# Eight cores, one hybrid decoder layer: a fourth place for u_b weights, x in eight blocks, gate products a tile step later

## The chip, the cores and the metric

The kernel runs as one program on the 8 cores of one Trainium2 chip. Each core has TensorE (PE in the profile), VectorE (DVE), ScalarE (ACT), GpSimd (POOL) and SyncE (SP), and moves data with 16 DMA engines. The metric is the device time of one execution in microseconds, that of the slowest core. Lower is better.

## The reference

One layer works on a prompt of 512 tokens and on 8 sampled sequences of 8 new tokens. All inputs are float32 and D is 2048.

```
proj = x @ w_in                       # D x 10240, cut into u_a, gate_a, u_b, gate_b, m_a, m_b
# branch a, pooling over windows of 2, 4, 8, 16 tokens
diff = pooled(u_a) - u_a;  y_a = (diff @ pool_w) * pool_scale * silu(gate_a)
# branch b, a gated linear recurrence over time, 16 channel blocks of 128
xc = conv4(u_b)
r, i = sigmoid(xc @ lru_wa + ba), sigmoid(xc @ lru_wx + bx)
a = exp(-8 * r * softplus(-L));  b = sqrt(1 - a*a) * i * xc;  h = scan(a, b)
y_b = h * silu(gate_b)
merged = sigmoid(m_a + b0) * (y_a @ w_proj_a) + sigmoid(m_b + b1) * (y_b @ w_proj_b)
y = layernorm(2**0.25 * x + merged @ w_out)
```

The outputs are y for all tokens and the last rows of u_a, u_b and h as states.

## The kernel before, in words

There are two roles. Cores 0 to 6 run the long one: each owns 64 prompt tokens, and since the recurrence needs the past, it computes u_b and the recurrence for 512 tokens, the 448 before its own too. Core 7 runs the short one: 64 prompt tokens and the 64 sampled ones. Each core reads all weights, so each moves some 138 MB.

Work on TensorE is of two sorts. **u_b** is made channel tile by channel tile, 16 tiles, channels on partitions and 512 tokens as columns. A tile has 8 ticks of 2 blocks of 128 rows of the weight. In the long role every operand is split into a high and a low fp32r part and multiplied three times (lines 531 to 533). A tile's weights are 2 blocks of 512 KB. **Rows** are the other products, with the core's own tokens as the stationary operand and 512 weight columns streamed. One row is one block of 512 KB, and there are 208 rows (line 66). In the long role a row of 64 tokens uses both halves of the array at once (line 588); the 16 rows of u_a have 80 tokens and do not (line 583). The last 64 rows are proj_b (32) and out (32).

`Plan` writes the order out by hand: it lays down the 8 ticks of a u_b tile and, in the long role, one batch of rows after each tile; the short role has two half batches. `LEFT` sets how many rows stay behind the last tile. `gates(n)` are the products with the two recurrence weight blocks of tile n (lines 543 to 545); before, they stand at the end of the ticks of tile n + 1. `follow` hangs the tasks of the other engines behind steps of TensorE: copy of u_b out of PSUM (`copy_ub`), convolution (`conv`), its split in high and low (`conv_split`), the activations and the scan. Each engine runs its tasks strictly in this order.

Weights land in a ring `raw` of 20 places of 512 KB. In the long role 3 are for u_b and 17 for rows; after the last tile 12 more places (`tail_raw`) come free, 8 of them when the first half of the last tile is used. `sync_program` on SP issues all weight loads in the order of use, one queue, and each waits until the place that it takes has been used (lines 473 to 484). A wait for a u_b place therefore holds back the rows behind it. x comes as four pieces of the core's own tokens (`x_own`) and eight of the older ones (`x_hist`). The merge biases are spread over 128 partitions (line 490). The split of weights is made by ScalarE (high part, line 662) and VectorE (low part, line 810).

## Time and profile before

| what | value |
|---|---|
| device time, 3 runs | 472.82 us median (472.76 to 473.91) |
| the profiled execution | 474.74 us, span of its slowest core 472.9 us |
| spans of the long cores 0 to 6 | 466.8 to 472.9 us |
| span of the short core 7 | 466.1 us |
| TensorE busy on core 0 | 429.0 us, 91% |
| data moved on core 0 | 138.06 MB, 292 GB/s over the span |

A span goes from the first to the last instruction of a core. In the tables of stretches a busy time is given for each engine, then the granted clock of TensorE (1.00 is 2.4 GHz, 0.50 is 1.2 GHz), the mean busy share of the 16 DMA engines, and what they moved in GB/s.

### The profile page before, as it was taken

The numbers are of one execution on the slowest core, as the hardware profiler recorded it, in microseconds if no ns is written. First come the engines' busy times: TensorE is split into PE (matmuls) and PEld (weight loads), VectorE is DVE, ScalarE is ACT, GpSimd is POOL, SyncE is SP. The second block draws the span as 40 slices with busy tenths as digits, with TensorE's granted clock in tenths as the row PEclk, the third lists the DMA queues.
The fourth block names the chain that finished last, engine by engine and source line by source line (L and its number), as shares of the span: only waits on it lengthen the run. The fifth ranks groups of instructions, "written<-read, shape, count | busy, mean of one in ns | idle before, by whom it ended". The sixth has DMA issues, their size and how long they took to land.

```text
span 472.9 us, 5093 instructions; the slowest of 8 cores (466.1 to 472.9 us)
## 1 busy us (share of the span) xinstructions
PE 429.0 (91%) x1780; PEld 237.7 (50%) x1780; DVE 242.5 (51%) x373; ACT 183.3 (39%) x248; POOL 29.5 (6%) x60
## 2 busy tenths in 40 slices
PE   6879999999999999999999999999999995895650
PEld 2647365384848483746565564748374722231100
DVE  2645164081837446636645765546564568622124
ACT  3630254212653625544636273563446265210000
POOL 0010101001000000010000001010101000010002
PEclk9888999999999999999999999999999999798995
DMA  7999999939698999999989899999999999999942
GB/s 185 322 330 322 325 325 326 315 117 307 223 301 285 286 316 264 328 334 325 328 254 329 274 322 334 293 302 301 347 298 304 336 340 318 304 319 314 316 161 49
DMA packets 41043, 138.06 MB, mean 292 GB/s; under 512 B 4851, under 2 KB 7651, under 8 KB 40690
## 3 DMA queue, kind: packets, MB, share of 16 engines
q1 hardware_dynamic: 37762, 132.66, 87.4%
q10 hardware_dynamic: 2912, 3.32, 2.4%
q0 software_dynamic: 336, 1.67, 1.4%
q8 instruction: 17, 0.28, 0.2%
q14 instruction: 16, 0.13, 0.1%
HBM read 137.01 MB, written 0.62 MB: 291 GB/s over the span
## 4 chain that ended last, share of the span: by engine, by line
PE 76%; DMA 13%; DVE 4%; SPq 2%; ACT 2%; issue 1%; POOL 0%; DVEq 0%; ACTq 0%
PE ps L588 28%; PE ps L531 13%; PE ps L532 12%; PE ps L533 12%; PE ps L583 6%; DMA sb_all_raw<-row_w 5%; DMA sb_long_tail_raw<-row_w 4%; DMA sb_all_raw<-ub_w 4%; PE ps L544 1%; PE ps L543 1%; PE ps L545 1%; SPq L480 1%; DVE sb_long_z L1068 1%; DVE sb_long_z L1067 1%; PE ps L598 1%
## 5 line engine op out<-in xcount | busy, mean ns | idle before, releaser
L531 PE MATMUL ps<-sb_long_x_s,sb_long_hi 128*128 128x512 f32 x256 | 105.6, 412 | 8.4 <-DVE sb_long_x_s L810 5.8
L532 PE MATMUL ps<-sb_long_x_s,sb_long_hi 128*128 128x512 f32 x256 | 102.8, 402 | 0.0
L533 PE MATMUL ps<-sb_long_x_s,sb_long_lo 128*128 128x512 f32 x256 | 102.7, 401 | 0.0
L588 PE MATMUL ps<-sb_all_raw,sb_long_x_own 128*64 128x512 f32 x448 | 100.3, 595 | 0.0
L810 DVE TENSOR_TENSOR sb_long_lo<-sb_all_raw,sb_long_hi 128x1024 fp32r<-128x1024 f32 x32 | 39.1, 1222 | 90.4 <-ACT sb_long_hi L662 90.4
L531 PEld LDWEIGHTS ps<-sb_long_x_s,sb_long_hi 128*128 128x128 f32 x256 | 49.2, 192 | 32.3 <-issue 9.2
L662 ACT ACTIVATE sb_long_hi<-sb_all_raw 128x1024 fp32r<-128x1024 f32 x32 | 33.8, 1057 | 72.9 <-DMA sb_all_raw<-ub_w 72.9
L588 PEld LDWEIGHTS ps<-sb_all_raw,sb_long_x_own 128*64 128x64 f32 x448 | 31.6, 137 | 58.9 <-issue 58.5
L533 PEld LDWEIGHTS ps<-sb_long_x_s,sb_long_lo 128*128 128x128 f32 x256 | 49.1, 192 | 12.0
L532 PEld LDWEIGHTS ps<-sb_long_x_s,sb_long_hi 128*128 128x128 f32 x256 | 49.3, 193 | 11.6 <-issue 0.5
L724 ACT ACTIVATE sb_long_low<-ps 64x512 f32<-64x512 f32 x22 | 13.1, 594 | 79.5 <-PE ps L588 79.4
L859 DVE SCALAR_TENSOR_TENSOR sb_long_conv_x<-sb_long_conv_ext,sb_long_params,sb_long_conv_x 128x512 f32<-128x512 f32 x48 | 36.1, 752 | 1.7
L1075 POOL TENSOR_TENSOR sb_long_small_lo<-sb_long_small_raw,sb_long_small_hi 128x256 fp32r<-128x256 f32 x16 | 17.3, 1079 | 269.8 <-ACT sb_long_small_hi L678 269.8
L974 DVE TENSOR_TENSOR sb_long_val<-ps,sb_long_low 64x512 f32<-64x512 f32 x18 | 12.3, 682 | 35.9 <-ACT sb_long_low L724 35.8
L583 PE MATMUL ps<-sb_all_raw,sb_long_x_own 128*80 128x512 f32 x64 | 27.9, 594 | 0.0
L588 PE MATMUL ps<-sb_all_raw,sb_long_m_s 128*64 128x512 f32 x80 | 20.1, 639 | 6.3 <-DMA sb_all_raw<-row_w 6.2
L696 ACT ACTIVATE sb_long_conv_x_hi<-sb_long_conv_x 128x512 fp32r<-128x512 f32 x16 | 10.1, 631 | 37.2 <-DVE sb_long_conv_x L859 37.2
L678 ACT ACTIVATE sb_long_small_hi<-sb_long_small_raw 128x256 fp32r<-128x256 f32 x16 | 6.6, 411 | 37.4 <-PE ps L545 37.4
L935 DVE SCALAR_TENSOR_TENSOR sb_long_val<-sb_long_z,ps 64x512 f32<-64x512 f32 x4 | 2.7, 679 | 35.1 <-PE ps L588 35.1
L716 ACT ACT_TABLE_LOAD x16 | 20.5, 1283 | 0.3
L915 DVE TENSOR_TENSOR_SCAN sb_long_root<-sb_long_decay,sb_long_gx 128x512 f32<-128x512 f32 x16 | 20.0, 1249 | 0.5
L588 PE MATMUL ps<-sb_all_raw,sb_long_yb_s 128*64 128x512 f32 x88 | 19.5, 594 | 0.0
(107 smaller groups left out, 417.6 us busy)
## 6 DMA issues: line engine op xcount, KB each, us to landing
sb_all_raw<-row_w SPq DMA_DIRECT2D x186, 512.0 KB, 12.2
sb_all_raw<-ub_w SPq DMA_DIRECT2D x32, 512.0 KB, 11.0
sb_long_tail_raw<-row_w SPq DMA_DIRECT2D x22, 512.0 KB, 18.9
sb_all_raw<-long_x_hist SPq DMA_DIRECT2D x8, 432.0 KB, 10.7
sb_long_small_raw<-lru_w ACTq DMA_DIRECT2D x16, 128.0 KB, 7.3
sb_long_bias<-b_merge SPq DMA_DIRECT2D x8, 256.0 KB, 12.7
sb_long_pool_w<-pool_w ACTq DMA_DIRECT2D x1, 1024.0 KB, 11.6
sb_long_x_own<-long_x_own SPq DMA_DIRECT2D x4, 160.0 KB, 9.5
```

Source lines behind the costliest of these rows:

```text
L531: pe.matmul(out, hi, b.x_s[:, k, 0:r.u], start=k == 0, stop=False)
L532: pe.matmul(out, hi, b.x_s[:, k, r.u:], start=False, stop=False)
L533: ins = pe.matmul(out, lo, b.x_s[:, k, 0:r.u], start=False, stop=k == DT - 1)
L583: ins = pe.matmul(bank[0:r.xo], b.x_own[:, k, :], w, start=first and a == 0, stop=last and a == 1)
L588: ins = pe.matmul(out, x, w, start=begin, stop=end)
L662: act.activation(dst, src, ACT.Copy).then_inc(s.hi_ready, 1)
L716: act.activation(b.root[:, :], b.half[:, :], ACT.Sqrt, scale=0.25).then_inc(s.root_ready, 1)
L724: act.activation(b.low[:, :], ps[OWN:P, BANK_ROW[u % 2], :], ACT.Copy).then_inc(s.row_low, 1)
L810: dve.tensor_tensor(dst, src, f32(hi), ALU.subtract).then_inc(s.dve_lo, 1)
L859: ins = dve.scalar_tensor_tensor(out=b.conv_x[:, :], in0=b.conv_ext[:, k:k + X], scalar=col(CONV_W + k * DT), in1=b.conv_x[:, :], op0=ALU. ...
L915: dve.tensor_tensor_scan(b.root[:, :], b.decay[:, :], b.gx[:, :], 0.0, ALU.mult, ALU.add).then_inc(s.h_ready, 1)
L1075: pool.tensor_tensor(b.small_lo[:, :], b.small_raw[:, :], f32(b.small_hi[:, :]), ALU.subtract).then_inc(s.small_lo, 1)
```

## The change

1. In both roles u_b has 4 places instead of 3, and rows have one less (16 in the long role, 14 in the short one).
2. Long role: x is loaded as 8 whole blocks of 512 KB that hold older and own tokens. GpSimd copies the own part into `x_own` (8 new copies, line 1169 of the new kernel), and a place of x is free only after that copy. The parameters, the first recurrence weights and `keep` are issued by SP behind the third x block instead of by ScalarE.
3. Long role: `gates(n)` stand behind the second tick of tile n + 1 instead of behind the eighth (for tile 0: the fourth, for tile 15: after six rows). The tasks on the other engines move with them (`WITH_N`, `FIRST_TILE`).
4. Long role: 54 rows are left behind the last tile instead of 59, the order of the units is another (`LONG_UNITS`: gate_b 0 and 1 ahead of u_a), and the second parts of proj_b are taken in pairs of panels.
5. Short role: `gates(n)` stand behind the half batch of rows at that tick instead of ahead of it, and the load and split of the recurrence weights come some ticks later.
6. The bias is spread over the 64 partitions that are read (long) or 96 (short) instead of 128.

```diff
-UB_RAW, UB_HI, AHEAD = 3, 2, 6
+UB_RAW, UB_HI, AHEAD = 4, 2, 6
...
+GATES_AT = {(1, 3): 0} | {(n + 1, 1): n for n in range(1, DT - 1)}
+WITH_N = {"small_hi": -3, "small_load": -1, "copy_ub": 0, "conv": 0.12, "conv_split": 0.36, "gate_tanh": 2, "decay_parts": 2, "gated": 2, "less": 3, "root": 3,
+          "decay": 4, "drive": 4, "scan": 5, "y_b": 6}
...
+LAST_BURST = 6
+LONG_LEFT = 3
+LONG_TAIL = {1: 2, 2: 2, 3: 2, 4: 2}
...
-        ticks, blocks = DT * UB_TICKS - ROWS_FROM, sum(s[0] == "row" for s in self.todo) - LEFT
+        ticks, blocks = DT * UB_TICKS - ROWS_FROM, sum(s[0] == "row" for s in self.todo) - (LONG_LEFT if edges else LEFT)
...
                 self.step(("u_b", n, t))
-                if n and t == GATES:
+                if edges and (n, t) in GATES_AT:
+                    self.step(("gates", GATES_AT[n, t]))
...
+                if n and t == GATES and not edges:
                     self.step(("gates", n - 1))
...
+    def mark(self, tick):
+
+        self.marks.append((tick, len(self.steps) - 1))
+
+    def reached(self, tick):
+
+        return max(i for at, i in self.marks if at <= tick + 1e-6)
+
+    def pair_last(self):
+
+        last = [s for s in self.todo if s[0] == "row" and self.units[s[1]][::2] == ("proj_b", 1)]
+        order = sorted(last, key=lambda s: (s[3] // 2, s[4], s[3]))
+        first = self.todo.index(last[0])
+        self.todo[first:first + len(last)] = order
...
-LONG = Role("long", SEQ - OWN, HIST + 1, 0, True, False, (), 0, 17, 12, UB_TICKS)
-SHORT = Role("short", 0, 0, 8, False, True, ON_X, 7, 15, 3, UB_TICKS // 2)
+LONG = Role("long", SEQ - OWN, HIST + 1, 0, True, False, (), 0, 16, 12, UB_TICKS)
+SHORT = Role("short", 0, 0, 8, False, True, ON_X, 7, 14, 3, UB_TICKS // 2)
...
+            sp.wait_ge(s.x_kept, plan.blocks[before][1] + 1)
...
+            sp.dma_start(raw, io[r.name + "_x"][which[0]]).then_inc(landed[plan.raw[j]], 16)
+            if which[0] == HEAD_LOADS:
+                sp.dma_start(b.params[:, :], io["params"]).then_inc(s.params_landed, 16)
+                sp.dma_start(b.small_raw[:, :], io["lru_w"][0]).then_inc(s.small_landed, 16)
+                sp.dma_start(b.keep[:, :], io[r.name + "_keep"]).then_inc(s.keep_landed, 16)
...
-                sp.dma_start(b.bias[:, m % 2, :], io["b_merge"][m].partition_broadcast(P)).then_inc(s.bias_landed, 16)
+                lanes = slice(OWN, P) if r.halves else slice(0, r.tok)
+                sp.dma_start(b.bias[lanes, m % 2, :], io["b_merge"][m].partition_broadcast(lanes.stop - lanes.start)).then_inc(s.bias_landed, 16)
...
+    for part in range(X_PARTS if r.older else 0):
+        j = plan.at["block", "x", part]
+        pool.wait_ge(landed[plan.raw[j]], 16 * plan.raw_count[j])
+        pool.tensor_copy(b.x_own[:, part * X_K:(part + 1) * X_K, :], x_block(raw_block(b, plan, j))[:, :, r.older:]).then_inc(s.x_kept, 1)
```

Three pieces of the order show what moves. On SP, long role, these are the loads from the batch behind tile 12 to those behind the last tile. Before (`row_w` are rows, `ub_w` is u_b):

```order
L490 DMA sb_long_bias<-b_merge 128x512
L484 DMA sb_all_raw<-row_w 128x1024 x4
L482 DMA sb_all_raw<-ub_w 128x1024 x2
L484 DMA sb_all_raw<-row_w 128x1024 x4
L490 DMA sb_long_bias<-b_merge 128x512
L484 DMA sb_all_raw<-row_w 128x1024 x6
L482 DMA sb_all_raw<-ub_w 128x1024 x2
L484 DMA sb_all_raw<-row_w 128x1024 x17
L484 DMA sb_long_tail_raw<-row_w 128x1024 x12
```

Now:

```order
L536 DMA sb_long_bias<-b_merge 64x512
L529 DMA sb_all_raw<-row_w 128x1024 x8
L536 DMA sb_long_bias<-b_merge 64x512
L527 DMA sb_all_raw<-ub_w 128x1024 x2
L529 DMA sb_all_raw<-row_w 128x1024 x11
L527 DMA sb_all_raw<-ub_w 128x1024 x2
L529 DMA sb_all_raw<-row_w 128x1024 x16
L529 DMA sb_long_tail_raw<-row_w 128x1024 x12
```

Ahead of the last two u_b blocks stand 11 rows instead of 10, behind them 54 instead of 59, and the last biases come earlier.

On ScalarE, long role, around the recurrence of tile 13: `conv_ext` is the copy of a u_b tile out of PSUM, `r_tanh` to `root` are the activations behind the gates, `conv_x_hi` is the split that the next gates need. Before:

```order
L703 ACTIVATE sb_long_r_tanh<-ps,sb_long_bias_ri 128x512
L704 ACTIVATE sb_long_i_tanh<-ps,sb_long_bias_ri 128x512
L686 ACTIVATE sb_long_conv_ext<-ps 128x512
L713 ACTIVATE sb_long_decay<-sb_long_r_tanh,sb_long_neg_c 128x512
L714 ACTIVATE sb_long_half<-sb_long_r_tanh,sb_long_pos_c 128x512
L716 ACT_TABLE_LOAD
L716 ACTIVATE sb_long_root<-sb_long_half 128x512
L724 ACTIVATE sb_long_low<-ps 64x512
L696 ACTIVATE sb_long_conv_x_hi<-sb_long_conv_x 128x512
```

Now:

```order
L748 ACTIVATE sb_long_r_tanh<-ps,sb_long_bias_ri 128x512
L749 ACTIVATE sb_long_i_tanh<-ps,sb_long_bias_ri 128x512
L758 ACTIVATE sb_long_decay<-sb_long_r_tanh,sb_long_neg_c 128x512
L759 ACTIVATE sb_long_half<-sb_long_r_tanh,sb_long_pos_c 128x512
L761 ACT_TABLE_LOAD
L761 ACTIVATE sb_long_root<-sb_long_half 128x512
L723 ACTIVATE sb_long_small_hi<-sb_long_small_raw 128x256
L731 ACTIVATE sb_long_conv_ext<-ps 128x512
L769 ACTIVATE sb_long_low<-ps 64x512
L741 ACTIVATE sb_long_conv_x_hi<-sb_long_conv_x 128x512
```

The recurrence of a tile is now through before the next tile is copied out; before, the two were interleaved.

On TensorE, short role, the gates of tile 1: lines 519 and 565 are u_b, 577 to 579 and 624 to 626 are split rows, 543 to 545 and 588 to 590 the gates. Before:

```order
L519 MATMUL ps<-sb_short_x_own,sb_all_raw 128x128 x8
L543 MATMUL ps<-sb_short_conv_x_hi,sb_short_small_hi 128x152
L544 MATMUL ps<-sb_short_conv_x_lo,sb_short_small_hi 128x152
L545 MATMUL ps<-sb_short_conv_x_hi,sb_short_small_lo 128x152
...
L577 MATMUL ps<-sb_short_hi,sb_short_x_s 128x512
L578 MATMUL ps<-sb_short_hi,sb_short_x_s 128x512
```

Now:

```order
L625 MATMUL ps<-sb_short_hi,sb_short_x_s 128x512
L626 MATMUL ps<-sb_short_lo,sb_short_x_s 128x512
L588 MATMUL ps<-sb_short_conv_x_hi,sb_short_small_hi 128x152
L589 MATMUL ps<-sb_short_conv_x_lo,sb_short_small_hi 128x152
L590 MATMUL ps<-sb_short_conv_x_hi,sb_short_small_lo 128x152
...
L565 MATMUL ps<-sb_short_x_own,sb_all_raw 128x128 x8
```

The five rows of the half batch have moved from behind the gates to ahead of them.

## Rows read from the trace of the kernel before

**Rows 1.** Spans and mean granted TensorE clock, by core

```profile
core 0: 472.9 us, clock 0.964
core 7: 466.1 us, clock 0.955
```

**Rows 2.** Busy time by stretch, core 0: us, engines, PEclk, DMA share, GB/s

```profile
0.00:12.00 12.00, 7.31 (x12) 2.98 (x12) 2.94 (x5) 4.20 (x6) 0.20 (x4) 1.00 0.73 187
96.00:108.00 12.00, 12.00 (x60) 9.92 (x60) 9.24 (x14) 2.00 (x3) 0.70 (x2) 1.00 0.48 144
384.00:396.00 12.00, 9.76 (x46) 3.69 (x44) 11.15 (x19) 9.93 (x15) 0.47 (x2) 1.00 1.01 333
```

**Rows 3.** The same by 4 us, core 0, late middle and tail

```profile
348.00:352.00 4.00, 4.00 (x19) 3.23 (x18) 1.44 (x3) 0.60 (x2) 0.00 (x0) 1.00 0.83 271
424.00:428.00 4.00, 2.57 (x12) 0.57 (x8) 2.05 (x3) 0.59 (x1) 0.00 (x0) 1.00 1.03 239
```

**Rows 4.** Waits of SP's queue, core 0: us in total, times, longest

```profile
SPq L482 <- PE ps L533: 153.2, 15, 15.0
```

**Rows 5.** SP's queue in order of time, core 0: start, us with waits, issues

```profile
336.38 11.75 SPq L482 DMA_DIRECT2D sb_all_raw<-ub_w  x2
348.18 17.14 SPq L484 DMA_DIRECT2D sb_all_raw<-row_w  x17
369.34 14.59 SPq L484 DMA_DIRECT2D sb_long_tail_raw<-row_w  x12
383.97 34.64 SPq L484 DMA_DIRECT2D sb_all_raw<-row_w  x20
418.65 20.52 SPq L484 DMA_DIRECT2D sb_long_tail_raw<-row_w  x10
```

**Rows 6.** The chain that ended last, core 0: start, us, what

```profile
108.44 9.59 PE ps L588 x44
...
341.98 0.43 PE ps L531
354.77 8.73 PE ps L588 x40
363.51 0.43 PE ps L531
...
437.79 18.48 DMA sb_long_tail_raw<-row_w
456.40 1.09 PE ps L588 x4
```

**Rows 7.** A wait of TensorE in the head, core 0

```profile
PE ps L531 <- DVE sb_long_lo L810: 2.7, 1, 2.7
```

**Rows 8.** Groups of the convolution, core 0: busy us, mean ns, idle before

```profile
L859 DVE SCALAR_TENSOR_TENSOR sb_long_conv_x<-sb_long_conv_ext,sb_long_params,sb_long_conv_x 128x512 f32<-128x512 f32 x48 | 36.1, 752 | 1.7
L696 ACT ACTIVATE sb_long_conv_x_hi<-sb_long_conv_x 128x512 fp32r<-128x512 f32 x16 | 10.1, 631 | 37.2 <-DVE sb_long_conv_x L859 37.2
```

**Rows 9.** VectorE and GpSimd in order of time, core 0: start, us

```profile
31.96 1.23 DVE L810 TENSOR_TENSOR sb_long_lo<-sb_all_raw,sb_long_hi 128x1024 fp32r<-128x1024 f32 x1 [5.64 <-ACT sb_long_hi L662]
...
32.34 1.43 POOL L1075 TENSOR_TENSOR sb_long_small_lo<-sb_long_small_raw,sb_long_small_hi 128x256 fp32r<-128x256 f32 x1 [31.89 <-ACT sb_long_small_hi L678]
107.30 0.73 POOL L1075 TENSOR_TENSOR sb_long_small_lo<-sb_long_small_raw,sb_long_small_hi 128x256 fp32r<-128x256 f32 x1 [25.68 <-ACT sb_long_small_hi L678]
```

**Rows 10.** Busy time by stretch, core 7, columns as in rows 2

```profile
48.00:60.00 12.00, 1.87 (x8) 1.78 (x8) 7.40 (x9) 4.72 (x7) 0.00 (x0) 0.54 0.98 321
348.00:360.00 12.00, 12.00 (x46) 6.73 (x45) 3.69 (x10) 1.57 (x2) 0.98 (x3) 1.00 0.34 122
```

**Rows 11.** Waits of TensorE ahead of the gates, core 7

```profile
PE ps L543 <- DVE sb_short_conv_x_lo L868: 25.3, 9, 12.0
```

**Rows 12.** The chain that ended last, core 7

```profile
405.41 48.08 PE ps L588 x112
```

More of the change, by code:

```diff
@@ L217, in ranks @@
         ub, rows = list(range(UB_RAW)), list(range(UB_RAW, self.r.ring))
-        raw, before = self.places(("u_b", "row", "x_hist"), {"u_b": ub, "row": rows, "x_hist": rows})
+        raw, before = self.places(("u_b", "row", "x"), {"u_b": ub, "row": rows, "x": rows})
         *_, half, last_ub = (j for j, b in enumerate(self.blocks) if b[0] == "u_b")
@@ L432, in lo_block, with x_block @@
     return b.lo[:, plan.raw[j], :]
-def own_piece(block):
-    each = HIST_PARTS // OWN_PARTS
-    return block[1] // each if block[0] == "x_hist" and block[1] % each == 0 else None
+def x_block(raw):
+    return raw.rearrange("p (k n) -> p k n", k=X_K)
 def own_tiles(part):
@@ L452 @@
 BIAS_WITH = 6
+HEAD_LOADS = 2
 def sync_program(sp, nc, r, b, plan, s, io, landed):
```

133 lines of the change are left out of this document (74 added, 59 removed).

## The prediction

> **What bounds the kernel now.** I read the spans by core first. Core 0 sets the time with 472.9 us, the short core 7 ends at 466.1 [rows 1]. So two programs must be followed: seven cores with the long role, and one with the short role only 6.8 us behind.
>
> Next the busy shares by stretch. On core 0 the DMA share is 0.73 in the first 12 us, near 1 in most of the middle, 0.48 between 96 and 108, and 1.01 in the tail, where TensorE has only 9.76 of 12 us to do [rows 2]. In the middle it is the other way round: TensorE is busy 12.00 of 12 us. The long role has two regimes: TensorE sets the pace up to the last u_b tiles, the transfers set it from there to the end.
>
> Where one passes into the other is read from SP's queue. SP waits 153.2 us for u_b places, 15 times, up to 15.0 us at a time [rows 4]. All loads go through this one queue, so rows for which a place is free wait behind a u_b block. The last such wait ends at 336.38 + 11.75 = 348.13 us, in the middle of tile 14 [rows 5], and there the DMA share is 0.83 for the last time [rows 3]. From 348.9 (348 plus what the queue still held, about 0.8 us) the transfers run without a gap until the last block lands at 437.79 + 18.48 = 456.27 [rows 6]. TensorE then has 1.09 us to do, and the norm and the stores fill the rest to 472.9: 16.6 us behind the last landing. This tail is the same in both kernels.
>
> **The price of a block.** Behind 348.13 go 17 + 12 + 20 + 10 = 59 rows [rows 5], the last u_b block, and three loads of GpSimd (x rows, gamma, beta, 512 KB each): 63 blocks in 456.3 - 348.9 = 107.4 us, or 1.70 us each. That takes in the three on 64 partitions, which run slower: 239 GB/s at a share of 1.03 [rows 3].
>
> **The price of TensorE's work.** 44 matmul records, 11 rows, take 9.59 us, 0.87 us a row [rows 6]. From 341.98 to 363.51 a tile with its gates and ten rows takes 21.5 us [rows 6]. A row costs the transfers 1.70 and TensorE 0.87, so rows left for the tail are paid by the transfers.
>
> **Fewer rows behind the last tile, and a fourth u_b place.** These belong together: what counts is how many blocks are still to come at the last moment at which SP is held back.
> With 4 places a u_b block waits for the block two tiles before it, which is used when its turn comes; what holds SP now is the ring of 16 row places. It is full at the latest when TensorE starts a batch: 11 rows of this batch, 5 of the next, and both u_b blocks between. The last such moment is the start of the batch ahead of the last tile. It is at 354.77 before [rows 6]. Now 4 more rows lie ahead of it, one of them in the head (below), so 3 to 4 times 0.87 later: 357.4 to 358.3, I take 357.9. The gates on the way are as many as before, 14.
> Then come 65 rows (11 + 54), less 16 that are there: 49, and the three of GpSimd: 52. The first place is freed one row later and the load needs a moment to start; from 354.77 to a first free place before is 0.87 us, and I allow 1.6. The last block lands at 357.9 + 1.6 + 52 x 1.70 = 447.9. Before it was 456.3: **8.4 us less**. Of these the five rows bring 5 x 1.70 less 3.1 of TensorE's time, 5.4, and the places the other 3.0.
> The transfers must be able to be that far ahead. They idle now wherever the places are full, 0.52 x 12 = 6.2 us in one stretch alone [rows 2]; the three blocks of lead cost 3 x 1.70 = 5.1 once. From one tile to the next they need 2 + 10.7 blocks of about 1.65, 21.0 us with the small loads, against 22.6 of TensorE (245.5 us over the 11 tiles from 108.44 + 9.59 = 118.03 to 363.51 [rows 6], plus a third of a row). That leaves a slack, and the lead stays. If they were never ahead, only the 5.4 would be left. At the other end, if the start of the last batch moves by no more than 2.6 and nothing is lost at the first place, it is 10.5.
>
> **The tail on TensorE.** Tile 15 starts at 363.51 before [rows 6]. Now it starts at 357.9 + 11 x 0.87 = 367.5 and ends, with the gates of tile 14 inside, 12.8 later, near 380.3. 54 rows take 47 us, so TensorE alone would be through at about 428 plus its waits, 20 us ahead of the transfers. The longer recurrence of the last tile lies in this cover: its gates now wait for the copy (under 0.75), four taps of up to 752 ns, 631 ns of split and one more of VectorE, some 5 us, against six rows, 5.2 us [rows 8]. If that cover were gone, up to 2 us would show. I take none.
>
> **Gates at the second tick.** They issue the same six matmuls. Their inputs were needed 20 us after the end of the tile, now 11 rows and 2 ticks after it, 9.6 + 2.8 = 12.4 us. The chain copy, taps, split is 5 us [rows 8]. I count nothing; behind the gates on TensorE are u_b and rows, and everything else is behind TensorE. The bounds are 0 and, with every tile late by 2 us, 15 x 2 = 30.
>
> **The head.** x as 8 whole blocks moves the same bytes in larger pieces. One row more is ahead of the second tile's weights (1.70 later). In the first 12 us only 187 GB/s pass at a share of 0.73 [rows 2]; whole blocks may win back as much, 0.27 x 12 = 3.2 at the most. TensorE waits 2.7 us for that tile now [rows 7] and does the extra row meanwhile. I take zero for both, with -3 and +3 as ends. The parameters land later, but are read only behind the fourth step.
> GpSimd gets 8 copies. Its product over 256 columns takes 0.73 us alone and 1.43 when it starts 0.4 us behind a split of VectorE, whose own 1.23 does not change [rows 9]: who starts second waits. A copy of 160 columns is put between 0 and 0.73. It starts at the landing, VectorE's split only behind ScalarE's, so most copies are over by then. Behind the splits of the head VectorE stands idle for 5.64 us up to 31.96 [rows 9], a cover for all but 0.2 of 8 x 0.73 = 5.8.
> The Trainium skill says this in "SBUF — State Buffer", section "Who interferes with whom": a VectorE instruction with two SBUF inputs and a GpSimd instruction that reads SBUF exclude each other, and the first holds the port to its end. The trace agrees for the case that GpSimd is second. By that rule the opposite case exists too, and would cost VectorE the length of each copy.
>
> **Bias on 64 partitions.** Half the bytes, 8 x 128 KB, worth 2 blocks or 3.4 us of transfer at most. It all lies in the middle, where transfers are ahead and only fill gaps. I count 0, with 0 and 1 as ends.
> The 64-partition loads of rows 3 move 239 GB/s at a full share, a quarter below the 333 of rows 2. The Trainium skill has a rule against halving: in "SBUF — State Buffer", section "Door 1: The DMA port swizzle", 64 adjacent partitions reach only half of the DMA ports. By that rule the saving would be nothing, by bytes 3.4 us; the sum is the same.
>
> **The short core.** It must get out of the way. TensorE waits 25.3 us in front of gates, once 12.0 [rows 11], and has 1.87 of 12 us to do between 48 and 60 [rows 10]. At 348 to 360 the DMA share is 0.34: the ring is full, so TensorE sets its end, and its last 48.08 us of rows are without a gap [rows 12]. A tile of the long role, 48 products and 6 of gates, takes from 341.98 to 354.77, 0.24 each [rows 6]; a split row is six of them, 1.4. With five rows moved ahead of the gates, 7 us of work fill each wait. Of nine waits 12.0 shrinks to about 4, the other eight, 13.3 in all, vanish. That is up to 21 us; transfers with a share near 1 up to 348 take some back. Half of it, 10, I expect: a span near 456. ScalarE now waits for the gates just issued instead of long finished ones; it has six blocks of lead for that. One row place less costs it at most 1.70.
>
> **Sum.** Span of core 0: 472.9 - 8.4 = 464.5. The profiled execution has 474.74, so 466.3 in its terms. The three timed runs have a median of 472.82, 1.9 lower; I predict in their terms: 472.82 - 8.4 = 464.4. A measurement here can tell 0.3% from no change, 1.4 us.
>
> **The rivals.**
> Only the rows count. SP is held as before, by biases that wait for a merge unit or by lower rates. Then 472.82 - 5.4 = 467.4. For it: the ring has 20 places as before. Against: rows 4 name u_b, not rows, as what SP waits for longest.
> The short core takes over. If moving the gates changes nothing there, its span of 466.1 stands, 6.8 below that of core 0: 472.82 - 6.8 = 466.0. Against it are rows 11.
> The head gains too: whole blocks arrive so much sooner that the wait of 2.7 us before the second tile goes [rows 7], and everything behind it comes earlier: 461.7. For it: the head share of 0.73. Against it: one more row stands ahead of those weights.
> Slower: the recurrence is too late for gates at the second tick. ScalarE and VectorE take their tasks strictly in order, and a wait of one for a sum or a landing delays the split. TensorE stands then in every tile, and transfers with it. At 8.4 / 15 = 0.56 us a tile the gain is gone; at 1.5 us the time is 472.82 - 8.4 + 22 = 486. Against it are 7 us of slack.
> The change doesn't do what it says: the last gap of the transfers stays at 348, by a wait I overlook, and the later TensorE eats the five rows: 472.8.
>
> **How the numbers follow.** Forecast 0.54, between 462 and 467. Only rows 0.14, short core 0.09, head 0.10, slower 0.08, nothing 0.05. Range 459.5 to 470: it leaves out the last two and the edges. Faster by over 1.4 us: 0.54 + 0.14 + 0.09 + 0.10 = 0.87. Same 0.05, slower 0.08.
>
> **What would show it.** SP's waits for u_b places fall from 153 us to a few tens, those for row places grow. DMA shares stay near 1 up to about 120 us instead of falling at 96. The last row block lands near 448 on core 0 and TensorE's last row follows it. On core 7 the wait of 12 us in front of the first gates is gone. Wrong is the prediction if TensorE waits in front of gates on the long cores, if core 7 is the slowest, or if TensorE, not a landing, releases the last rows.

## The result and the profile after

| | time | ratio to before |
|---|---|---|
| before, beside it | 472.86 us median (472.76 to 473.91) | |
| after | 479.47 us median (478.95 to 482.37, 4 runs) | 1.0141, 95% interval 1.0113 to 1.0169 |
| forecast | 464.4 us, range 459.5 to 470 | 0.982 |

The change makes the kernel 6.6 us slower. The forecast was 15 us too low, of the wrong sign, and the time lies outside the range. One profiled execution of each is compared below: 474.74 us before, 479.04 after. The spans by core of the kernel after (span, mean granted clock; before: [rows 1]):

```profile
core 0: 474.4 us, clock 0.961
core 1: 477.1 us, clock 0.964
...
core 6: 468.7 us, clock 0.965
core 7: 451.8 us, clock 0.961
```

All long cores are slower by 1 to 7 us and the short core is 14 us faster. So the loss is in the long role. I stay on core 0, which the forecast was worked out on; its own span grows by only 1.5 us, that of core 4 by 7.0.

First the stretches of 12 us, kernel after, core 0 (columns as in [rows 2]):

```profile
12.00:24.00 12.00, 10.04 (x36) 7.02 (x36) 8.54 (x8) 7.42 (x7) 4.72 (x6) 0.89 1.00 336
36.00:48.00 12.00, 10.00 (x36) 7.56 (x36) 8.20 (x23) 4.37 (x7) 0.19 (x1) 0.86 0.99 321
60.00:72.00 12.00, 3.98 (x12) 3.22 (x13) 7.61 (x12) 3.49 (x4) 0.42 (x1) 0.60 1.00 345
96.00:108.00 12.00, 12.00 (x46) 8.16 (x45) 3.20 (x4) 4.36 (x6) 0.00 (x0) 1.00 0.90 298
108.00:120.00 12.00, 12.00 (x46) 6.53 (x45) 9.04 (x14) 4.95 (x7) 1.10 (x3) 1.00 0.25 78
360.00:372.00 12.00, 12.00 (x54) 7.96 (x54) 8.11 (x12) 8.06 (x11) 1.11 (x3) 1.00 0.96 320
```

Between 60 and 72 us TensorE works 3.98 of 12 us, at a mean granted clock of 0.60. In the kernel before it is busy 12.00 of 12 from 36 us on. In the kernel after it is so from 72 us to 396. The transfers run at a share of 1.00 through that hole, so they don't cause it by being idle. They pay for it later: at 108 to 120 their share is 0.25, because the ring is full and TensorE is late in emptying it (SyncE's queue takes 29.8 us for the ten rows that it issues from 92.5 on). Part of this dip is not new: before, the share was 0.48 at 96 to 108 and 0.66 at 120 to 132.

What ended the hole is in TensorE's timeline (start, duration, line, operation, and in brackets the idle time before it and what ended that), kernel after, core 0:

```profile
32.69 0.50 PE L576 MATMUL ps<-sb_long_x_s,sb_long_hi 128*128 128x512 f32 x1 [2.54 <-DVE sb_long_lo L853]
...
40.55 0.50 PE L588 MATMUL ps<-sb_long_conv_x_hi,sb_long_small_hi 128*128 128x512 f32 x1 [2.00 <-DVE sb_long_conv_x_lo L911]
...
59.32 0.40 PE L578 MATMUL ps<-sb_long_x_s,sb_long_lo 128*128 128x512 f32 x1
68.02 0.66 PE L680 MATMUL ps<-sb_long_ident,sb_long_gate_tok 64*128 64x64 f32 x4 [8.30 <-DVE sb_long_gate_tok L1029]
68.60 0.79 PE L576 MATMUL ps<-sb_long_x_s,sb_long_hi 128*128 128x512 f32 x1
69.19 0.63 PE L577 MATMUL ps<-sb_long_x_s,sb_long_hi 128*128 128x512 f32 x1
```

There are two new waits. One is 2.00 us in front of the gates of tile 0, which the change moved up to the fourth tick of tile 1 (1.8 and 2.0 us on cores 1 and 6, 0.3 to 0.4 on the others). The other is **8.30 us in front of L680, the turn of the first gate_b unit**. A turn is a transposition on TensorE, here of the silu of gate_b. The change puts it directly behind the first tick of tile 2 (the line `if edges and (n, t) == (2, 0): self.turn_due(True)` in the diff). On cores 1 to 5 the wait is 8.1 to 9.6 us, on core 6 it is 6.5. Behind it the matmuls start 0.43 us apart (69.19, 69.62) instead of 0.23.

Why is the silu that the turn needs so late? ScalarE of the kernel after, core 0:

```profile
49.35 0.63 ACT L761 ACTIVATE sb_long_root<-sb_long_half 128x512 f32<-128x512 f32 x1
54.39 1.06 ACT L707 ACTIVATE sb_long_hi<-sb_all_raw 128x1024 fp32r<-128x1024 f32 x1 [4.41 <-DMA sb_all_raw<-ub_w]
55.36 0.40 ACT L723 ACTIVATE sb_long_small_hi<-sb_long_small_raw 128x256 fp32r<-128x256 f32 x1
57.32 0.36 ACTq L717 DMA_DIRECT2D sb_long_small_raw<-lru_w  x1
57.81 0.60 ACT L731 ACTIVATE sb_long_conv_ext<-ps 128x512 f32<-128x512 f32 x1 [2.05 <-POOL sb_long_small_lo L1118]
...
65.23 1.28 ACT L788 ACT_TABLE_LOAD   x1
66.52 0.63 ACT L788 ACTIVATE sb_long_gate_tok<-sb_long_val 64x512 f32<-64x512 f32 x1
```

and VectorE of the same core:

```profile
46.67 0.69 DVE L918 SCALAR_TENSOR_TENSOR sb_long_gx<-sb_long_i_tanh,sb_long_conv_x 128x512 f32<-128x512 f32 x1 [1.40 <-ACT sb_long_i_tanh L749]
55.48 1.23 DVE L853 TENSOR_TENSOR sb_long_lo<-sb_all_raw,sb_long_hi 128x1024 fp32r<-128x1024 f32 x1 [8.12 <-ACT sb_long_hi L707]
56.62 1.21 DVE L923 SCALAR_TENSOR_TENSOR sb_long_decay<-sb_long_decay,sb_long_half 128x512 f32<-128x512 f32 x1
...
60.06 1.22 DVE L958 TENSOR_TENSOR_SCAN sb_long_root<-sb_long_decay,sb_long_gx 128x512 f32<-128x512 f32 x1
61.20 0.52 DVE L899 TENSOR_SCALAR sb_long_conv_x<-sb_long_conv_ext,sb_long_params 128x512 f32<-128x512 f32 x1
...
67.18 0.68 DVE L1029 SCALAR_TENSOR_TENSOR sb_long_gate_tok<-sb_long_gate_tok,sb_long_val 64x512 f32<-64x512 f32 x1 [1.25 <-ACT sb_long_gate_tok L788]
```

Both engines take their tasks in one fixed order. VectorE is through at 47.36 and idle for 8.12 us, because the next task in its order is the split of the first block of tile 2, and that block lands at 54.4. Work that was ready stands behind it: the recurrence of tile 0 (root is there at 49.98), and the copy of tile 1 on ScalarE, ready when TensorE ends tile 1 at 49.3 but made at 57.81. (After the landing ScalarE waits 2.05 us more, for GpSimd's split of the small weights, which stands behind the same landing.) Then all of it runs after the landing, one thing behind the other: recurrence up to 61.2, convolution, sum, table load, tanh, silu. The last step of the silu (L1029) starts at 67.18, 12.8 us after the landing. The split of this block, with a wait for its landing, stood in the kernel before too. Its VectorE and its TensorE, core 0:

```profile
56.51 1.23 DVE L810 TENSOR_TENSOR sb_long_lo<-sb_all_raw,sb_long_hi 128x1024 fp32r<-128x1024 f32 x1 [14.44 <-ACT sb_long_hi L662]
```

```profile
76.33 0.46 PE L633 MATMUL ps<-sb_long_ident,sb_long_gate_tok 64*128 64x64 f32 x4
```

VectorE stood idle there for 14.44 us, but TensorE wanted the silu only at 76.33.

Now the tail. The chain of waits of the kernel after, core 0 (start, duration, what; before: [rows 6]):

```profile
30.29 24.08 DMA sb_all_raw<-ub_w
...
346.39 9.59 PE ps L635 x44
368.78 9.59 PE ps L635 x44
...
440.94 16.77 DMA sb_long_tail_raw<-row_w
457.85 1.09 PE ps L635 x4
```

The batch of rows ahead of the last tile starts at 368.78 instead of the forecast 357.9: **10.9 us late**. From there the last block lands after 88.9 us, at 457.71. The forecast was 447.9 - 357.9 = 90.0 for this stretch. And from the landing to the end are 16.7 us, as before. So the tail does what the forecast said, from a start that is 10.9 us late.

SyncE's queue (kernel after, core 0: engine, line, what was waited for, us, times, longest; L527 issues u_b blocks, L529 rows):

```profile
SPq L529 <- PE ps L635: 228.4, 114, 16.7
SPq L529 <- PE ps L630: 34.2, 16, 15.4
...
SPq L527 <- PE ps L635: 9.3, 15, 1.4
```

The waits for u_b places are down from 153.2 us [rows 4] to 9.3, and those for row places have taken over, as forecast.

### The profile page after: what moved, and what is told of

Read it like the earlier page. It is cut to its first block, busy times and chain, and to the rows that moved or that the text cites. A ratio compares the mean times of both kernels' runs of the same rounds, so it can differ in the third digit from the quotient of the medians.

```text
span 477.1 us, 5096 instructions; the slowest of 8 cores (451.8 to 477.1 us)
## 1 busy us (share of the span) xinstructions
PE 428.7 (90%) x1780; PEld 237.4 (50%) x1780; DVE 248.9 (52%) x369; ACT 182.3 (38%) x244; POOL 32.9 (7%) x68
## 4 chain that ended last, share of the span: by engine, by line
PE 71%; DMA 17%; DVE 6%; ACT 2%; issue 2%; SPq 1%; DVEq 0%; ACTq 0%
PE ps L635 25%; PE ps L576 12%; PE ps L578 11%; PE ps L577 11%; PE ps L630 6%; DMA sb_all_raw<-row_w 5%; DMA sb_all_raw<-ub_w 5%; DMA sb_long_tail_raw<-row_w 4%; DMA sb_all_raw<-long_x 2%; PE ps L588 2%; PE ps L589 2%; PE ps L590 2%; DVE sb_long_conv_x L902 1%; DVE sb_long_z L1111 1%; DVE sb_long_z L1110 1%
## 5 line engine op out<-in xcount | busy, mean ns | idle before, releaser
L577 PEld LDWEIGHTS ps<-sb_long_x_s,sb_long_hi 128*128 128x128 f32 x256 | 48.9, 191 | 11.1 <-issue 0.2
L918 DVE SCALAR_TENSOR_TENSOR sb_long_gx<-sb_long_i_tanh,sb_long_conv_x 128x512 f32<-128x512 f32 x16 | 11.1, 693 | 69.1 <-ACT sb_long_i_tanh L749 69.1
L748 ACT ACTIVATE sb_long_r_tanh<-ps,sb_long_bias_ri 128x512 f32<-128x512 f32 x16 | 11.0, 689 | 85.6 <-PE ps L590 81.0
L769 ACT ACTIVATE sb_long_low<-ps 64x512 f32<-64x512 f32 x22 | 13.1, 594 | 64.0 <-PE ps L635 63.5
L1118 POOL TENSOR_TENSOR sb_long_small_lo<-sb_long_small_raw,sb_long_small_hi 128x256 fp32r<-128x256 f32 x16 | 13.4, 839 | 300.8 <-ACT sb_long_small_hi L723 300.8
L635 PE MATMUL ps<-sb_all_raw,sb_long_yb_s 128*64 128x512 f32 x104 | 24.0, 613 | 4.3 <-DVE sb_long_val L1017 4.3
L731 ACT ACTIVATE sb_long_conv_ext<-ps 128x512 f32<-128x512 f32 x16 | 9.6, 598 | 42.0 <-PE ps L578 36.3
L635 PE MATMUL ps<-sb_all_raw,sb_long_m_s 128*64 128x512 f32 x80 | 18.9, 599 | 3.3 <-DMA sb_all_raw<-row_w 3.3
## 6 DMA issues: line engine op xcount, KB each, us to landing
sb_all_raw<-ub_w SPq DMA_DIRECT2D x32, 512.0 KB, 10.9
```

Of the source, the lines that this page charges most:

```text
L577: pe.matmul(out, hi, b.x_s[:, k, r.u:], start=False, stop=False)
L635: ins = pe.matmul(out, x, w, start=begin, stop=end)
L769: act.activation(b.low[:, :], ps[OWN:P, BANK_ROW[u % 2], :], ACT.Copy).then_inc(s.row_low, 1)
L1118: pool.tensor_tensor(b.small_lo[:, :], b.small_raw[:, :], f32(b.small_hi[:, :]), ALU.subtract).then_inc(s.small_lo, 1)
```

## The experiments

Each run is compared with the kernel before on the same chip. The runs were made on four chips, here called A to D, and three of these granted TensorE a lower clock whatever the kernel. In the kernel before it was 0.87 to 0.95 on all cores of A and B, and 0.86 to 0.92 on cores 0 and 1 of D; C was undisturbed. So ratios count, and on D the cores 2 to 6 at a clock of 0.955 or more. Where a ratio is called one of medians, no interval could be worked out. On A and B the short core of the kernel before takes 491 us and is often the slowest, so each ratio there also holds what the change does for the short core. Therefore the seven long cores are given by themselves too: the difference of their median spans from those of the kernel before, averaged over the cores.

**Two edits of the first tiles, to find what holds the turn.** The recurrence of tile 0 ahead of the split:

```
-FIRST_TILE = {..., "less": 5, "root": 5, "decay": 6, "drive": 6, "scan": 7, "y_b": 10}
+FIRST_TILE = {..., "less": 4, "root": 4, "decay": 4, "drive": 4, "scan": 4, "y_b": 10}
```

> The changed kernel with one edit: the five recurrence steps of the first tile (less to scan) stand ahead of the split of the first block of the third tile instead of behind it, in the fixed order of VectorE. Theory 'the queue': in the changed kernel TensorE stands still from 59.7 to 68.0 us on core 0 in front of the first gate_b turn, because ScalarE and VectorE wait in order for a block that lands at 54.4 us and still have 4.8 us of recurrence of the first tile before the convolution and the silu that the turn needs. Then the wait shrinks from 8.3 to 3 to 4 us and the time falls by 4 to 6, to 473.5 to 475.5. Rival 'late landing': the landing at 54.4 alone sets the turn, or the silu waits for something else; then the wait stays at 8 and the time at 479.5. Rival 'rates': the loss lies in the middle, in slower transfers; then also 479.5.

The turn later, and tile 1's gates and recurrence behind it:

```
-                if edges and (n, t) == (2, 0):
+                if edges and (n, t) == (2, 6):
...
+GATES_AT = {k: n for k, n in GATES_AT.items() if n != 1} | {(2, 7): 1}
```

> The changed kernel with the first gate_b turn six steps of the third tile later (behind the seventh product instead of the first), and with it the gates and the recurrence of the second tile, which must stand behind it. Theory 'the queue': TensorE has 6 x 1.41 = 8.5 us of products between, which covers the wait of 8.3 us in front of the turn, and the 2 us at half clock behind it go too. Everything behind moves 10 us up on every long core: 468.5 to 470.5 instead of 479.5, and the batch ahead of the last tile starts near 359 on core 0 instead of 368.8. Rival 'rates' (the late middle comes from transfers, the wait only took time that was idle anyway): the time stays within 2 us of 479.5.

TensorE's longest wait of the head in each (a_recur_first, core 2, then a_turn_late, core 2):

```profile
64.82 0.66 PE L680 MATMUL ps<-sb_long_ident,sb_long_gate_tok 64*128 64x64 f32 x4 [6.81 <-DVE sb_long_gate_tok L1029]
```

```profile
69.23 0.79 PE L578 MATMUL ps<-sb_long_x_s,sb_long_hi 128*128 128x512 f32 x1 [6.61 <-DVE sb_long_lo L855]
```

With the recurrence first the wait is 4.9 to 6.9 us on the long cores, against 6.5 to 9.6. It shrinks by less than the 4.8 us of work that was moved, and by less than I expected. With the turn later the wait is not covered but moves: TensorE passes the first half of tile 2 and stands 3.7 to 6.8 us in front of its second half, whose split stands behind the same work. On the undisturbed cores 2 to 6 of chip D the medians are 466.0 to 474.3 and 465.3 to 474.0. The expectations had 473.5 to 475.5 and 468.5 to 470.5 for the time, some 2 us above the span of the slowest core; the first was missed narrowly, the second clearly. And against the kernel before on the same cores they are 4.6 and 5.1 us longer on average, while the change itself was 4.4 longer on these cores where its result was measured. So neither edit shows a gain in time. What they show is in the traces: the turn itself is not the cause. It is the first to feel a queue of work on ScalarE and VectorE that starts only at the landing.

**The split put behind the work that is ready**, and with it the turn, the gates of tile 1 and its recurrence two ticks later:

```
+        if self.r.halves:
+            made[self.at["block", "u_b", 2, 0]] = self.at["end", 0] + 3
...
-                if edges and (n, t) == (2, 0):
+                if edges and (n, t) == (2, 2):
```

> The changed kernel with the split of the first block of the third tile moved from ahead of the second tile's copy and convolution to behind them on ScalarE and VectorE (nothing else needs it before 58 us), and the first gate_b turn, the second tile's gates and recurrence two steps later. Theory 'a landing awaited in order': the copy of the second tile is ready at 49 us but waits behind a block that lands at 54.4; with the split behind it the wait of 8.3 us of TensorE falls to 1 to 3 and the time to 470 to 474. In the two earlier variants the wait fell to 5 to 6.8 only (recurrence first) or moved to the next split (turn later), which speaks for this. Rival: it is ScalarE's and VectorE's work, not the order, that fills the time; the wait then only moves to the split and stays near 6.

```profile
62.62 0.53 PE L580 MATMUL ps<-sb_long_x_s,sb_long_hi 128*128 128x512 f32 x1 [0.85 <-DVE sb_long_lo L857]
67.05 0.46 PE L684 MATMUL ps<-sb_long_ident,sb_long_gate_tok 64*128 64x64 f32 x4
```

That is a_split_late on core 0. The turn (L684) has no wait at all, and the wait for the split is 0.85 us (0.85 to 3.34 on the long cores). The ratio is 0.996, 0.991 to 1.001, at 493.12 against 495.8 us (chip B). In units of the 472.86 us of the result this is 471, inside the expectation. The long cores alone are 0.9 us slower than before, so the rest is the short core's. Most of the wait came from the order and not from the amount of work: the same tasks with the landing waited for behind them leave 0.85 to 3.3 us of it.

**The same for tile 0**, beside the change once more:

```
-GATES_AT = {(1, 3): 0} | {(n + 1, 1): n for n in range(1, DT - 1)}
+GATES_AT = {(1, 5): 0} | {(n + 1, 1): n for n in range(1, DT - 1)}
...
+FIRST_TILE = {"conv": 1, "conv_split": 1.36, "gate_tanh": 6, ...}
```

> The changed kernel once more, to stand on the same chip as the three beside it. If the chip runs undisturbed 479.5 against 472.8 (1.014); the wait of 8 to 9.6 us of TensorE in front of the first gate_b turn is there on each long core.

> The variant with the late split, and the same for the first tile: its convolution stands behind the split of the second tile's second block, and its gates two steps later. So the wait of 2.0 us in front of the first gates goes too, and with it the stretch at the lower clock level behind it. Theory 'waits in order in the first two tiles cost all of the loss': 467 to 470, ratio 0.988 to 0.994 (the late split alone gave 0.996). Rival 'the gates at the second step cost something in every tile': no better than 0.996.

On chip A, where before takes 495.26 us, the change takes 499.77 (a ratio of medians of 1.009, with waits of 6.5 to 9.5 us in front of the turn on the long cores), and this variant 494.28 (0.998). It misses the 0.988 to 0.994 that I expected. The wait in front of the first gates goes, but TensorE waits 3.8 to 4.7 us for the split of tile 2's first block. VectorE of a_two_fixes, core 0:

```profile
54.76 0.52 DVE L903 TENSOR_SCALAR sb_long_conv_x<-sb_long_conv_ext,sb_long_params 128x512 f32<-128x512 f32 x1
...
59.75 1.23 DVE L857 TENSOR_TENSOR sb_long_lo<-sb_all_raw,sb_long_hi 128x1024 fp32r<-128x1024 f32 x1 [0.25 <-ACT sb_long_hi L711]
```

Here the block has long landed when its split comes at 59.75. It now stands behind the parameters, the recurrence and the convolution, which keep VectorE busy for 11.1 of the 16 us from 44 to 60. That is the rival of the run before, in part. I read it so that with the recurrence this early the work itself is 1 to 4 us too much for the head; no run separates that from a still better order.

**The old order in the head.** First in the first two tiles alone, with the tasks of the other engines moved along, and then with the units in an order nearer to the old:

```
-GATES_AT = {(1, 3): 0} | ...
+GATES_AT = {(1, 7): 0, (2, 7): 1} | ...
```

> The changed kernel with the old order of gates and recurrence in the first two tiles only; from the third tile on the gates stand at the second step as in the change. The first gate_b turn stands at the end of the third tile again. Theory 'only the order of the first two tiles costs': the ratio of the variant with the old order in all tiles, 0.981, so 463 to 466. Rival 'the gates at the second step cost in every tile': 0.985 or more. By my own bound a cost of 0.56 us a tile would already be 8 us.

> The changed kernel with the old order in the first two tiles and with the first u_a unit ahead of the second gate_b unit. With cheap gate_b rows there, TensorE reaches the third tile at 55 us, before its block has landed, and stands for 1.7 us, and later for 2.0 behind a sum at 89 us. Theory 'order of the units': with u_a rows (0.44 us a record instead of 0.22) between, both waits go and it comes level with the tail parts alone, 0.982 to 0.987. Rival 'gates at the second step cost in every tile': it stays 0.006 above them.

late_heads takes 491.63 us, a ratio of medians of 0.993. That misses the 0.981 of the theory and lies where the rival had put it. But on the same chip the change takes 499.77 us, and the tail parts alone (p_all2b, below) 488.26. So the old order in the first two tiles by itself takes back 8.1 of the 11.5 us between them, more than the spread of the executions: all but one of those of the change lie between 498.06 and 502.08 (one at 529.45), those of late_heads between 489.61 and 494.35. What is left of waits in its head, 1.7 and 2.0 us on core 0, is about the rest, as the table below shows.

late_units takes 476.87 on chip C, the undisturbed one, 1.0026 (1.0005 to 1.0046), worse than I expected and worse than the rival had put it. Its trace says why; TensorE, core 0:

```profile
PE ps L632 <- DVE sb_long_ua_tok L987: 7.1, 1, 7.1
```

The copy of the u_a sums stands on VectorE behind the recurrence of tile 1, which I had put at the end of the third tile, and TensorE waits 7.1 us for it at 91.5 (5.0 to 7.1 on the long cores). So this run does not answer directly what it was made for, but shows the mechanism once more: one task behind a long series in a fixed order, and TensorE stands.

**The old order in all tiles.** The change with the old places of gates, convolution and recurrence on the long cores, the old order of the units and of the rows behind the last tile, and no forced turn, but with the new head loads, places and number of rows; and the same with the bias on all partitions:

```
-GATES_AT = {(1, 3): 0} | {(n + 1, 1): n for n in range(1, DT - 1)}
+GATES_AT = {(n, GATES): n - 1 for n in range(1, DT)}
```

```
-                lanes = slice(OWN, P) if r.halves else slice(0, r.tok)
+                lanes = slice(0, P)
```

> The changed kernel whose long cores have the old order of products, turns, gates, convolution and recurrence (lru products at the eighth step of the next tile, old order of the units, old burst behind the last tile), but keep four places, five rows more ahead, x in eight whole blocks, the loads of the head on SyncE and the bias on 64 partitions. Theory 'only the new order of the first tiles costs': no wait of TensorE above 1 us between 40 and 130 us, and 464 to 467, within 1.5 of the run that has the old head. If the head as blocks costs or gains by itself, the difference to that run shows it.

> The same with the bias on all 128 partitions again. I priced the smaller bias at 0 to 1 us: equal to the run with 64 partitions within 1 us. If the bytes count in full it is 3.4 us slower than that run.

485.7 and 486.27 us against 495.8 on chip B: 0.981 (0.972 to 0.990) and 0.982 (0.976 to 0.989). No wait of TensorE above 1 us lies between 40 and 130 us. With the old order the change is 1.0 to 2.8% faster than before on this chip, and 7.4 us faster than a_split_late. The change as it stands was not run on chip B. The long cores alone gain 4.7 us, 1%; the rest is the short core's. The two differ by 0.6 us, less than the error of some 3 us, so the bias on half the partitions shows no effect.

**Waits and time side by side.** TensorE's waits from 20 to 130 us, mean of the seven long cores in one profiled execution, and the medians of the time, always against the tail parts alone on the same chip (described next):

| chip | kernel | waits | more than tail parts | time more than tail parts |
|---|---|---|---|---|
| A | after (after2) | 13.1 | 9.4 | 11.5 |
| A | a_two_fixes | 8.4 | 4.8 | 6.0 |
| A | late_heads | 7.0 | 3.4 | 3.4 |
| B | a_split_late | 7.0 | 3.0 | 5.9 |
| B | a_old_recur | 3.7 | -0.3 | -1.5 |
| C | late_units | 10.3 | 5.8 | 6.4 |

The waits are from one execution each, so good to about 1 us. They account for nearly all of the time in the rows of late_heads and late_units and for four fifths of it in those of the change and a_two_fixes. The stretch at the lower clock level behind the long wait, near 2 us, comes on top in the change. In a_split_late 2.9 us stay unexplained. late_heads and late_units have the gates at the second tick from tile 2's on, and leave 0.0 and 0.6 us for all these tiles together.

**The tail parts alone on the kernel before**, with the second parts of proj_b in pairs and the short core's gates behind its half batch:

```
-UB_RAW, UB_HI, AHEAD = 3, 2, 6
+UB_RAW, UB_HI, AHEAD = 4, 2, 6
...
-        ... sum(s[0] == "row" for s in self.todo) - LEFT
+        ... sum(s[0] == "row" for s in self.todo) - (3 if r.halves else LEFT)
```

> The kernel before with three parts of the change and nothing else: four u_b places (16 and 14 row places), five rows more ahead of the last tile, and the gates of the short core behind its half batch. Head, gates and recurrence of the long cores stay as before; only the last proj_b rows are paired, as they must be when fewer are left. Theory 'the tail was priced rightly and the head lost it': 464.4 (462 to 467), with the last row block landing near 448 on core 0. Rival 'places are worth nothing, only rows count': 467.4. Rival 'the tail gains nothing': 472.8 or above.

> The kernel before with five rows more ahead of the last tile (paired last rows) and the gates of the short core behind its half batch, but with three u_b places and the old 17 and 15 row places. My price for the rows alone is 5.4 us: 467.4. If the rows carry all of the gain it comes out equal to the run with four places (464.4); if the places carry all, it stays at 472.8.

On the undisturbed cores 2 to 6 of chip D the medians were 465.5, 468.8, 468.7, 467.3, 463.1 before, 462.8, 465.7, 465.7, 463.7, 458.6 with the rows alone (3.4 less on average) and 464.4, 460.2, 460.9, 462.7, 458.8 with the places too (5.3 less). Both gains are smaller than forecast. The time did not follow: the two executions of p_all with all cores at a clock of 0.96 or more take 474.95 and 473.85 us, against an expected 464.4. The reason is a surprise on core 7: 473 us in both kernels, where before has 469 and the variants of the change 448. What engines waited for, p_all, core 7:

```profile
ACT sb_short_small_hi L684 <- PE ps L551: 107.4, 15, 17.3
...
PE ps L583 <- DVE sb_short_lo L816: 19.5, 15, 3.8
```

I had moved the short core's gates, but not two small tasks of ScalarE that the change moves in the same place of its code. The conversion of the small weights (L684) must wait for the gates of the tile before, and these are now half a batch later. So ScalarE stands 107 us in front of it in fifteen waits, and TensorE waits 19.5 us for splits behind it. With the two tasks later on the short core (`end + 1` instead of `end - 2`, `end + 4` instead of `end + 2`):

> As the run before with four places, five rows more ahead of the last tile and the short core's gates behind its half batch, and now also ScalarE's conversion and load of the small lru weights later on the short core (three steps and two), as in the changed kernel. There core 7 had 473 us instead of 452: the long cores were at 457 to 464.5 and core 7 set the time. Theory 'queue on ScalarE': with the gates half a batch later, a conversion two steps before the end of the tile waits for the gates of the tile before, and everything behind it on ScalarE waits too; put later, core 7 falls to 450 to 456, the slowest long core sets the time: 465 to 467. Rival: core 7 owes its 452 to other parts of the change; then it stays near 473 and the time at 474 to 475.

> The kernel before with four u_b places, five rows more ahead of the last tile, paired last rows and the short core as in the changed kernel, once more, on the chip of the three beside it: 464 to 467 if the chip runs undisturbed, ratio 0.982 to 0.985.

> The tail parts alone on the kernel before (four u_b places, five rows more ahead of the last tile, paired last rows, short core as in the changed kernel). If the chip runs undisturbed: 464 to 467 against 472.8, ratio 0.982 to 0.987; at a lower granted clock 0.982 to 0.986 as twice before.

> The same with three u_b places and the old 17 and 15 row places. The prediction gives the five rows 5.4 us and the fourth place 3.0: then this stands 3 us (0.006) above the run with four places. On the undisturbed cores 2 to 6 of an earlier chip the medians of the two differed by 2 us. Rival: the place is worth nothing, equal.

| run | time | before on that chip | ratio |
|---|---|---|---|
| p_all2 | 487.21 | 495.8 | 0.982 (0.974 to 0.990) |
| p_all2b | 488.26 | 495.26 | 0.986 (medians) |
| p_all2c | 470.45 | 475.73 | 0.9894 (0.9845 to 0.9943) |
| p_rows2 | 472.15 | 475.73 | 0.9942 (0.9913 to 0.9971) |

Core 7 is at 456.3 in p_all2c, 17 us below p_all, by two tasks. **p_all2c is faster than both kernels**, than before by 5 us, 0.6 to 1.6%. The first two ratios lie near the forecast's 0.982, but there core 7 was among the slowest of before (490.7), so the short core is part of that gain; the long cores gain 4.2 us in both. The undisturbed chip C has less in the ratio: 5.3 us with the fourth place, 2.8 to 3.6 with the rows alone. The expectation of p_all2c, 0.982 to 0.987, was narrowly missed.

## Why the prediction was wrong, point by point

**The step that failed is "The head"**, and with it the bounds of -3 to +3 that it gave. It priced x, one row, and GpSimd's copies. It did not price the order in which the first tiles now run: the turn of gate_b drawn up by seven ticks, the gates of tile 0 four ticks earlier, and a recurrence behind a split that waits for a landing. The forced turn stands in the diff, and the prediction does not speak of it at all. The sum on core 0: TensorE's waits from 20 us to 130 are 1.54 + 2.54 + 2.00 + 8.30 = 14.4 us against 1.44 + 0.64 + 2.65 = 4.7, so 9.7 more (9.5 as the mean of the long cores). The head was put at 0, with 3 as the worst. That is most of the 10.9 us by which the batch ahead of the last tile is late, and with the old order in the first two tiles 8.1 us of time come back. The matmuls at the lower clock level add little to the difference, as the kernel before has about as many of them (14, behind its wait of 2.65) as the kernel after (16, behind the two new ones). It was to be had from the trace of before: VectorE there waits 14.4 us up to 56.5 for the landing of this very block, and a turn that needs 12 us of work behind it can't run at 59.

**"Gates at the second tick", counted as nothing**, was right in the middle and wrong for tile 0. A tile period in the middle is 368.78 - 346.39 = 22.4 us for 11 rows, as before, and TensorE is busy 12.00 of 12 in every stretch from 72 to 396. For tile 0 it costs 2.0 us on core 0 and part of the time at the lower clock. There too TensorE has 12 us of rows, wait and four ticks between the end of the tile (26.6) and the gates (38.55), and copy, taps and split take the 5 us of the forecast (35.56 to 40.5). What the comparison of 5 with 12.4 left out is when the copy begins. ScalarE, kernel after, core 0:

```profile
30.24 1.06 ACT L707 ACTIVATE sb_long_hi<-sb_all_raw 128x1024 fp32r<-128x1024 f32 x1 [6.72 <-DMA sb_all_raw<-ub_w]
...
35.56 0.60 ACT L731 ACTIVATE sb_long_conv_ext<-ps 128x512 f32<-128x512 f32 x1 [3.85 <-issue]
```

The copy stands in ScalarE's order behind the split of the block that lands at 30.2, and behind four loads that ScalarE issues from 33.26 on. So it starts 9 us after the sums are there. It is the same mechanism as at the turn.

**The rival "the recurrence is too late"**, 486 with a chance of 0.08, names the mechanism (tasks strictly in order, a wait for a landing delays what stands behind). It put it into every tile. It happens in the first three only. The range left this rival out.

**The tail: right in the kernel after, 3 us too large by itself.** Where the row batch ahead of tile 15 starts, where the last block lands, means over cores 0 to 5 of one profiled execution each, from timelines and chains like those above:

| kernel | batch starts | last landing | between |
|---|---|---|---|
| before | 353.0 | 454.6 | 101.6 |
| forecast | + 3.1 | - 8.4 | 90.0 |
| after | 368.8 (+ 15.7) | 459.1 (+ 4.5) | 90.3 |
| p_all2c | 357.2 (+ 4.2) | 448.7 (- 5.9) | 91.5 |
| p_rows2 | 356.8 (+ 3.8) | 450.9 (- 3.7) | 94.1 |

The stretch from the last start to the last landing, which the forecast made of a full ring, 52 blocks and 1.70 us each, is hit to 0.3 us in the kernel after; as the spread between cores below shows, that close a hit is partly luck. In p_all2c it is 1.5 longer and the start 1.1 later than forecast, so of the 8.4 us the parts alone bring 5 to 6: the rows 3 to 4 (forecast 5.4), the place about 2 (3.0). On core 0 of p_all2c the stretch is 94.6 us, on core 2 it is 89.1: chain of waits, core 0:

```profile
357.09 6.18 PE ps L594 x28
...
407.34 27.63 DMA sb_all_raw<-row_w
435.12 16.53 DMA sb_long_tail_raw<-row_w
451.79 1.09 PE ps L594 x4
```

Its blocks cost (94.6 - 1.6) / 52 = 1.79 us. Why one core moves them slower than another, and whether its lead was full, the runs don't settle. The price of a block was read from one core and one execution, and its spread from core to core is as large as the term of 3 us that hung on it.

**The rival "only the rows count"** is not what happened: p_rows2 stands 1.7 us above p_all2c in time and 2.2 in the landing.

**The short core.** Forecast near 456, measured 451.8: better, and the wait of 12 us in front of its first gates [rows 11] is gone; on its TensorE the longest wait from 40 to 70 us is 2.65. The forecast took half of 21 us, and it was two thirds (the 21 should have been 20: the wait of 12.0 less 7 us of work leaves 5, not 4). It did not see what p_all showed: the gates alone, without the two small tasks, make this core slower.

**GpSimd's copies, counted as nothing,** cost nothing. VectorE's nine splits from 9.36 to 23.56 us take 1.22 or 1.23 us each, as the splits of the same size did before. One of them and two of the copies, kernel after, core 0:

```profile
18.95 1.23 DVE L853 TENSOR_TENSOR sb_long_x_s<-sb_all_raw,sb_long_x_s 128x1024 fp32r<-128x1024 f32 x1 [0.31 <-ACT sb_long_x_s L707]
```

```profile
8.30 0.32 POOL L1169 COPY sb_long_x_own<-sb_all_raw 128x160 f32<-128x160 f32 x1 [7.85 <-DMA sb_all_raw<-long_x]
...
19.41 0.95 POOL L1169 COPY sb_long_x_own<-sb_all_raw 128x160 f32<-128x160 f32 x1 [0.59 <-DMA sb_all_raw<-long_x]
```

A copy takes 0.32 us alone. The one that starts at 19.41, inside the split of 18.95 to 20.18, ends at 20.36, just behind it. The rule of the Trainium skill that the prediction weighed ("SBUF — State Buffer", "Who interferes with whom") has two sides. This trace agrees where GpSimd comes second: its instruction is the one that waits. That it holds up VectorE is shown by no run here, as no split started well inside a copy.

**The bias** shows no effect, as forecast, within an error of some 3 us. **x in whole blocks** too: a_old_recur, which has them, and p_all2, which has not, come out within 0.001 of each other, each to about 0.009. On core 0 the second tile's first tick starts at 32.69 instead of 33.24 although one row more stands ahead of it.

**What would show it.** SyncE's waits went as forecast. The DMA share did not stay near 1 up to 120 us: it is 0.90 at 96 to 108 but 0.25 at 108 to 120, since the ring is full while TensorE is late. The last landing was to be near 448 and is at 457.7. TensorE waiting in front of gates on long cores was named as what would make the prediction wrong, and it does, for 2.0 us on core 0. The larger wait is in front of something not named.

## What to carry to other kernels

Where an engine works through a list in fixed order, write down for the first tiles when each block lands, and what stands behind the instruction that waits for it. A wait that costs nothing as long as nobody needs the work behind it becomes a stall as soon as one step is drawn ahead. An order that is right in the steady state must be checked in the first tiles by itself, where the landings set the time: here the steady part cost next to nothing and the first three tiles nearly all of it. And when a step is moved later, look at every task that waits for it on in-order engines: two small tasks were worth 17 us on the short core.

## What the runs showed of the hardware

Behind the wait of 8.3 us TensorE works at the lower of its two clock levels. Nine matmuls start 0.43 us apart instead of 0.23, up to 72.6, which adds just under 2 us to the wait. The mean granted clock of the stretch from 60 to 72 us is 0.60.

The same program gets a different clock on different chips. The kernel before took 472.86, 475.73, 495.26 and 495.8 us on four of them, the latter two at mean granted clocks of 0.87 to 0.95 on all cores, in each of 7 and 13 executions. The tail parts had a ratio of 0.989 on the chip at 0.97, and 0.982 and 0.986 on those at 0.9: on the slower two the short core of before is among the slowest (491 us), so what the tail parts do for it counts in the time. A gain of a few tenths of a per cent is a property of kernel and chip together.
